# Seven block products in place of eight in the up projection of a retention and convolution layer

## What was changed

The weights of a group (`a` and `b`, each in two halves of the features) and `h` (two halves of the features by two halves of the tokens) are seen as 2 x 2 blocks. Groups 6 to 21, sixteen of 22, are computed from seven block products of four matmuls each instead of eight. Four sums of blocks of `h` (once in a stage) and four sums of weight blocks (once for two groups) are made by VectorE in bf16. The running sum `B` lives in a PSUM bank that ScalarE writes and matmuls add to; two dummy matmuls in a stage open these banks. ScalarE copies partial sums out of PSUM, VectorE adds two of them per group, and the product of the gate for the second token half goes to GpSimd. The buffers of the sums lie where the next stage's `xT` and carried states are loaded, so that these loads are issued after the first unit of the down projection instead of within the output projection. The first tile of the down projection is split in two parts, the first of them ahead of the last products.

```diff
+        HALF = TS // 2
+        xsum = [V3(SET[0], 4 * TS * i, 4, HALF, BF16) for i in range(4)]
+        wsum = [[V3(XR, 3072 + 6144 * p + 2048 * i, 4, 256, BF16) for i in range(3)] for p in range(2)]
+        tmp = [V3(XT, 4 * HALF * i, 1, HALF, F32) for i in range(8)]
...
+        def x_sums():
+            b11, b12, b21, b22 = [(hT((k, k + 4), c, c + HALF), hT.c((k, k + 4), c, c + HALF)) for k in (0, 4) for c in (0, HALF)]
+            t1, t2, t3, t4 = [(v((0, 4)), v.c()) for v in xsum]
+            return [lambda o=o, a=a, b=b: tt_op("dve", o[0], a[0], b[0], ALU.subtract, [a[1], b[1]], [o[1]])
+                    for o, a, b in ((t1, b12, b11), (t3, b22, b12), (t2, b22, t1), (t4, b21, t2))]
...
+        def seven(s, js, fills, tail):
...
+                def p1():
+                    v["A"] = bank()
+                    prod(v["A"], w_half(s, ("UA", jp), 0), hx(0, 0), ji, True)
+                    wdone(s, ("UA", jp))
+                    act(ps(B), f"P{B}", ps(v["A"]), f"P{v['A']}", AF.Copy)
+
+                def p5():
+                    v["F"] = bank()
+                    prod(v["F"], sw(0), sx(0), ji, True)
+
+                def p6():
+                    prod(B, sw(1), sx(1), ji, False)
+                    v["u2"] = new()
+                    act(v["u2"](0), v["u2"].c(), ps(B), f"P{B}", AF.Copy)
+
+                def p2():
+                    A = v["A"]
+                    prod(A, w_half(s, ("UA", jp), 1), hx(4, 0), ji, False)
+                    wdone(s, ("UA", jp))
+                    v["a1"] = new()
+                    act(v["a1"](0), v["a1"].c(), ps(A), f"P{A}", AF.Silu)
+                    rel(A)
+
+                def p7():
+                    prod(B, w_half(s, ("UB", jp), 0), sx(2), ji, False)
+                    wdone(s, ("UB", jp))
+                    v["u3"] = new()
+                    act(v["u3"](0), v["u3"].c(), ps(B), f"P{B}", AF.Copy)
+
+                def c22():
+                    tt_op("dve", v["u3"](0), ps(v["F"]), v["u3"](0), ALU.add, [f"P{v['F']}", v["u3"].c()], [v["u3"].c()])
+
+                def p4():
+                    prod(B, w_half(s, ("UB", jp), 1), sx(3), ji, False)
+                    wdone(s, ("UB", jp))
+                    tt_op("dve", z(0, 0, HALF), ps(B), v["a1"](0), ALU.mult, [f"P{B}", v["a1"].c()], [z.c(0, 0, HALF)])
+
+                def p3():
+                    F = v["F"]
+                    prod(F, sw(2), hx(4, HALF), ji, False)
+                    tt_op("dve", v["u2"](0), ps(F), v["u2"](0), ALU.add, [f"P{F}", v["u2"].c()], [v["u2"].c()])
+                    rel(F)
+                    act(v["u2"](0), v["u2"].c(), v["u2"](0), v["u2"].c(), AF.Silu)
+
+                def z2():
+                    tt_op("pool", z(0, HALF, TS), v["u3"](0), v["u2"](0), ALU.mult, [v["u3"].c(), v["u2"].c()], [z.c(0, HALF, TS)])
+                for off, fn in ((0, p1), (1, p5), (3, p6), (4, p2), (6, p7), (8, c22), (9, p4), (12, p3), (14, z2)):
+                    put(7 * n + off, fn)
...
             def prefetch():
-                if s + 1 < NST:
-                    load_xT(s + 1)
-                    load_Ss(s + 1, 0)
-                    if s == 0:
-                        S.dma("sp", "mask", [(maskt((4, 8)).rearrange("p a b -> p (a b)"), mask_d[:, 512:1024])], writes=[maskt.c((4, 8))])
+                if s == 0:
+                    S.dma("sp", "mask", [(maskt((4, 8)).rearrange("p a b -> p (a b)"), mask_d[:, 512:1024])], writes=[maskt.c((4, 8))])
...
+            q0 = NEARLY // 2
+            early = x_sums() + w_sums(s, q0) + w_sums(s, q0 + 1)
             for j in range(NEARLY):
                 run(ups[j, 1])
-                ln_apply(j, step=1)
-            load_ln(1)
-            for j in range(NEARLY, NJ):
-                run(ups[j, 0] + ups[j, 1])
-            run([unit_down(s, t, 0) for t in range(NT)])
+                run(early[2 * j:2 * j + 2])
+            js = list(range(NEARLY, NJ))
+            fills = []
+            for q in range(2, len(js) // 2):
+                fills += [(14 * q - 10 + 2 * i, fn) for i, fn in enumerate(w_sums(s, q0 + q))]
+            fills += [(14 * t + 10, lambda t=t: ln_apply(t, step=1)) for t in range(NT)]
+            fills.append((14 * NT, lambda: load_ln(1)))
+            d0 = first_down(s, 14)
+            seven(s, js, fills, [(7, d0[0])])
+            d0[1]()
+            if s + 1 < NST:
+                load_xT(s + 1)
+                load_Ss(s + 1, 0)
+            run([unit_down(s, t, 0) for t in range(1, NT)])
```

More of the change, by code:

```diff
@@ L967, in units_up, with tt_op @@
             return units
+        def tt_op(eng, o, a, b, op, rd, wr):
+            S.op(eng, lambda: (nc.vector if eng == "dve" else nc.gpsimd).tensor_tensor(out=o, in0=a, in1=b, op=op), reads=rd, writes=wr)
+        def x_sums():
[3 more added lines that the diff above has]
+                    for o, a, b in ((t1, b12, b11), (t3, b22, b12), (t2, b22, t1), (t4, b21, t2))]
@@ new lines, in w_half, with w_sums, at, go @@
+        def w_half(s, key, i):
+            o = wslot[s, key] * 4096 + 2048 * i
+            return WR.ap(o, 1024, BF16).rearrange("p (k n) -> p k n", k=4), WR.cells(o, 2048)
+        def w_sums(s, jp):
+            def at():
+                a = [w_half(s, ("UA", jp), i) for i in range(2)]
+                b = [w_half(s, ("UB", jp), i) for i in range(2)]
+                return a, b, [(v((0, 4)), v.c()) for v in wsum[jp % 2]]
+            def go(o, x, y, op):
+                tt_op("dve", o[0], x[0], y[0], op, [x[1], y[1]], [o[1]])
+            def s1():
+                a, b, w = at()
+                go(w[0], b[0], b[1], ALU.add)
+            def s2():
+                a, b, w = at()
+                go(w[1], w[0], a[0], ALU.subtract)
+            def s3():
+                a, b, w = at()
+                go(b[0], a[0], b[0], ALU.subtract)
+            def s4():
+                a, b, w = at()
+                go(w[2], a[1], w[1], ALU.subtract)
+            return [s1, s2, s3, s4]
@@ new lines, in seven, with put, new, prod @@
+        def seven(s, js, fills, tail):
+            at = {}
+            def put(slot, fn):
+                at.setdefault(slot, []).append(fn)
+            seeds = [bank() for _ in range(2)]
+            for b in seeds:
+                w, wcell = w_half(s, ("UA", js[0] // 2), 0)
+                S.pe([(lambda: nc.tensor.matmul(P[b][:, 0:HALF], w[:, 0, 0:128], hT(0, 0, HALF), start=True, stop=True, skip_group_check=True),
+                       [wcell, hT.c(0, 0, HALF)])], [f"P{b}"])
+            ntmp = [0]
+            def new():
+                ntmp[0] += 1
+                return tmp[ntmp[0] % 8]
+            def prod(b, w, x, ji, start):
+                cols = slice(ji * 128, ji * 128 + 128)
+                S.pe([(lambda k=k: nc.tensor.matmul(P[b][:, 0:HALF], w[0][:, k, cols], x[k][0], start=(start and k == 0), stop=(k == 3),
+                                                        skip_group_check=True),
+                       [w[1], x[k][1]]) for k in range(4)], [f"P{b}"])
+            def hx(k0, c):
+                return [(hT(k0 + k, c, c + HALF), hT.c(k0 + k, c, c + HALF)) for k in range(4)]
+            def sx(i):
+                return [(xsum[i](k), xsum[i].c(k)) for k in range(4)]
+            def act(o, oc, i, ic, func):
+                S.op("act", lambda: nc.scalar.activation(out=o, in_=i, func=func), reads=[ic], writes=[oc])
+            def one(n, j):
+                jp, ji = divmod(j, 2)
+                z = zT[j]
+                B = seeds[n % 2]
+                v = {}
+                def sw(i):
+                    return wsum[jp % 2][i]((0, 4)), wsum[jp % 2][i].c()
+                def ps(b):
+                    return P[b][:, 0:HALF]
+                def p1():
[38 more added lines that the diff above has]
+                    put(7 * n + off, fn)
+            for n, j in enumerate(js):
+                one(n, j)
+            for slot, fn in fills:
+                put(slot, fn)
+            base = 7 * (len(js) - 1)
+            for off, fn in tail:
+                put(base + off, fn)
+            for slot in sorted(at):
+                run(at[slot])
+            for b in seeds:
+                rel(b)
@@ L1032, in unit_down, with first_down, part, u @@
             return u
+        def first_down(s, cut):
+            tt = (0, 128)
+            hold = {}
+            def part(lo, hi):
+                def u():
+                    b = hold["b"] = hold.get("b", None) if lo else bank()
+                    S.pe([(lambda j=j, key=key: nc.tensor.matmul(P[b][:, :], zT[j](0, *tt), wv(s, key, 4)[:, j % 4, :], start=(j == 0), stop=(j == NJ - 1)),
+                           [wc_(s, key), zT[j].c(0, *tt)]) for j, key in ((j, ("D", j // 4)) for j in range(lo, hi))], [f"P{b}"])
+                    if hi == NJ:
+                        S.op("dve", lambda: nc.vector.scalar_tensor_tensor(out=hh(0, 0, 512), in0=hh(0, 0, 512), scalar=ALPHA, in1=P[b][:, :],
```

(7 more changed lines are left out.)

## What the kernel has to compute

```python
h = layer_norm(DEEPNORM_ALPHA * x + m @ w_o, ln1_g, ln1_b)
a, b = jnp.split(h @ w_up, 2, axis=-1)          # w_up: 1024 x 5632, so a and b have 2816 columns each
y = layer_norm(DEEPNORM_ALPHA * h + (jax.nn.silu(a) * b) @ w_down, ln2_g, ln2_b)
```

## The kernel as it stood

| | before |
|---|---|
| two runs | 1599.23 us and 1695.29 us |
| profiled execution, its own time | 1605.04 us |
| span of the slowest core in it | 1604.0 us |
| spans of the 8 cores | 1588.3 to 1604.0 us |
| TensorE busy | 1565.5 us (98% of the span) |
| VectorE, ScalarE, GpSimd busy | 826.2, 426.1, 257.3 us |
| mean granted TensorE clock, by core | 0.996 to 0.999 |

### Its profile

How to read it: one execution, slowest core, us unless ns; L and a number is a source line. 1 busy time by engine, 2 the same in 40 slices (tenths; PEclk the granted TensorE clock), 3 DMA queues, 4 the chain that set the end, 5 groups by cost and what they waited for, 6 DMA issues and landing times.

```text
span 1604.0 us, 27177 instructions; the slowest of 8 cores (1588.3 to 1604.0 us)
## 1 busy us (share of the span) xinstructions
PE 1565.5 (98%) x9118; PEld 865.7 (54%) x9118; DVE 826.2 (52%) x1528; ACT 426.1 (27%) x857; POOL 257.3 (16%) x468
## 2 busy tenths in 40 slices
PE   5999999999999999999999999999999799999997
PEld 2555566655664455556665566445555456556654
DVE  3566672257223756678326722375667732473226
ACT  1555511112110055551111211005555111121100
POOL 2122210112001222221011200122222010021101
PEclk9999999999999999999999999999999999999999
DMA  9955696579963599969656996369999995478521
GB/s 188 165 97 93 98 205 101 82 126 161 169 105 54 123 200 194 128 121 203 105 85 121 156 167 105 54 127 199 183 134 84 157 178 112 80 131 158 104 42 79
DMA packets 87782, 207.45 MB, mean 129 GB/s; under 512 B 32992, under 2 KB 34656, under 8 KB 87648
## 3 DMA queue, kind: packets, MB, share of 16 engines
q0 software_dynamic: 40752, 149.70, 59.3%
q1 hardware_dynamic: 46320, 54.96, 16.4%
q10 hardware_dynamic: 576, 1.05, 0.3%
HBM read 329.11 MB, written 19.96 MB: 218 GB/s over the span
## 4 chain that ended last, share of the span: by engine, by line
PE 94%; DMA 2%; issue 1%; DVE 1%; POOL 1%; DVEq 0%; ACTq 0%; POOLq 0%; SPq 0%
PE P L954 21%; PE P L554 15%; PE P L755 12%; PE P L834 12%; PE P L1013 9%; PE P L856 8%; PE P L519 7%; PE P L920 4%; PE P L708 2%; PE P L642 2%; PE P L638 1%; DMA sb_cst<-cs 1%; DMA sb_W<-wb 1%; POOL sb_stat L892 1%; PE P L602 1%
## 5 line engine op out<-in xcount | busy, mean ns | idle before, releaser
L954 PE MATMUL P<-sb_R,sb_W 128*128 128x384 bf16 x2112 | 345.6, 326 | 0.0
L954 PEld LDWEIGHTS P<-sb_R,sb_W 128*128 128x128 bf16 x2112 | 206.3, 98 | 136.0
L188 POOL DMA_DIRECT2D sb_W<-wb x278 | 152.7, 554 | 770.0 <-PE P L954 283.0
L554 PE MATMUL P<-sb_W,sb_xT 128*128 128x512 bf16 x1104 | 255.0, 379 | 0.0
L755 PE MATMUL P<-sb_xT,sb_W 128*128 128x384 bf16 x1152 | 198.5, 328 | 10.5 <-issue 10.5
L554 PEld LDWEIGHTS P<-sb_W,sb_xT 128*128 128x128 bf16 x1104 | 106.7, 98 | 125.2 <-issue 2.8
L519 PE MATMUL P<-sb_xT,sb_W 128*128 128x384 bf16 x768 | 142.5, 331 | 17.9 <-ACT sb_xT L1054 15.9
L755 PEld LDWEIGHTS P<-sb_xT,sb_W 128*128 128x128 bf16 x1152 | 112.2, 98 | 87.1 <-issue 14.0
L849 DVE TENSOR_TENSOR sb_scr<-P,sb_scr 128x384 f32<-128x384 f32 x96 | 53.4, 557 | 193.0 <-PE P L856 162.4
L959 ACT ACTIVATE sb_scr<-P 128x384 f32<-128x384 f32 x132 | 64.7, 490 | 265.4 <-PE P L954 253.5
L834 PE MATMUL P<-sb_xT,sb_W 128*128 128x384 bf16 x768 | 133.1, 326 | 0.0
(11 more groups left out here) (97 smaller groups left out, 1651.9 us busy)
## 6 DMA issues: line engine op xcount, KB each, us to landing
sb_W<-wb POOLq DMA_DIRECT2D x278, 512.0 KB, 10.7
sb_xres<-xp SPq DMA_DIRECT2D x16, 512.0 KB, 14.0
sb_xres<-sret SPq DMA_DIRECT2D x16, 512.0 KB, 15.1
ss_o<-sb_xres SPq DMA_DIRECT2D x16, 512.0 KB, 21.5
yp<-sb_RA SPq DMA_DIRECT2D x15, 512.0 KB, 4.4
sb_lnp<-lnp SPq DMA_DIRECT2D x12, 512.0 KB, 11.4
sb_xT<-xT POOLq DMA_DIRECT2D x5, 768.0 KB, 14.1
sb_cst<-cs SPq DMA_DIRECT2D x6, 384.0 KB, 9.9
```

The costliest lines, as they stand in the source:

```text
L188: (self.E[q].dma_start_transpose if turn else self.E[q].dma_start)(out=o, in_=i).then_inc(self.dsem[key], 16)
L554: S.pe([(lambda kc=kc: nc.tensor.matmul(P[b][:, :], xtile(s, kc, t), ws[kc // 4][:, kc % 4, :], start=(kc == 0), stop=(kc == 7)), [wc_(s, ...
L954: S.pe([(lambda kc=kc: nc.tensor.matmul(P[b][:, 0:n], w[:, kc, ji * 128:ji * 128 + 128], hT(kc, c0, c0 + n), start=(kc == 0), stop=(kc == 7)),
```

## Expected

TensorE was taken to bound the up projection; 30.4 us of removed matmuls less 11 us given back (9 for waits, some 2 for the late load) made 19 us off 1599, so 1580 us, range 1566 to 1600.

## Measured

The changed kernel takes 1577.64 us (median of 12 runs, 1574.02 to 1610.55) against 1595.07 us for the kernel before (median of 10). By the ratio that is 19.6 us; the two medians differ by 17.4. A few executions of either kernel, at a lower granted clock on one die, lie far above the others, and the ratio leaves them out.

What follows compares the result with a forecast made beforehand.

Steps and rivals of the forecast that it cites:

- The main cause, removed matmuls: Up projection on TensorE: 192 matmuls dropped and 6 dummies added, 186 x 0.164 = 30.4 us saved, all on the path setting the end.
- The chain that gives some of it back: Block products: where a layer norm pass precedes VectorE's sum after p3, TensorE waits about 0.5 us, 18 times, 9 us.
- The chain goes on over ScalarE: Before p4: p3, VectorE sum, silu, copy of p7, about 1.8 us with some waits, against three slots of 0.65 us.
- The late load of the next stage's input: Loading the next stage's input later was expected to give back some 2 us.
- VectorE's load: Per group, beside 4.6 us of TensorE: three passes, two weight sums and some layer norm work, at most 4.9 us.
- The rival of the forecast: VectorE falls behind in every group; each of 48 waits about 1 us for its PSUM bank, costing 48 us: 1617 us.

## Afterwards

### Why the prediction was right, and what it had wrong

The forecast was 1580 us, a little faster and within 2%; the kernel took 1577.64 against 1595.07 us, a ratio of 0.9877.

- **The main cause, removed matmuls: right.** The kernel became faster because TensorE, which had no idle time in the up projection, has 186 matmuls fewer, worth 186 x 0.164 = 30.4 us. The count fell by exactly 186. From the output projection to the second tile of the down projection the three stages together lost 19.4 us, which is those 30.4 us less 11.0 us of gaps between products. With most of the gaps taken out (below) the kernel took 1566.69 us, 28 us less than before.
- **The chain that gives some of it back: right in place, 2 us short in total, wrong in its parts.** The forecast said that a layer norm pass ahead of VectorE's addition after the product p3 would make TensorE wait 18 times for 0.5 us, 9 us in all. From start to start 11.0 us were lost in three stages. But the large gap is 0.38 us in its plain form and comes five times in a stage, not six, because the pass alone does no harm: VectorE has 1.95 us between the ends of p4 and p3, and its product, the pass and a weight sum of 0.68 us ahead of it together take 2.26 us. Without the sum they fit. With the pass two slots later in the queue 5.7 us of the 11.0 went, with most of the weight sums left out 7.4 us. The rest is gaps of 0.13 us in every second group, for which the forecast allowed nothing (0.9 us in the second stage), and 0.63 us at the start of each stage, where two groups are not yet interleaved.
- **The chain goes on over ScalarE: right.** The forecast named addition, silu, copy of p7, p4. With the silu issued one product later the gaps ahead of p4 went, and five of 0.33 us a stage ahead of p6 took their place, where p1's copy stood behind the same silu; 4.0 of the 11.0 us went. That it was not more comes from a step that was not foreseen: the later silu made GpSimd's product later, a weight sum on VectorE was held behind it and took 1.53 us, and the addition came 1.90 us after p3's start in place of 1.30. With the silu and the pass both moved, 8.9 of the 11.0 us went, and what is left is nearly all in the first group of a stage. So the large gaps come from one late addition that three engines, each working in order, hand on.
- **The late load of the next stage's input: wrong.** 2 us were set aside for it. From the second tile of the down projection to the next output projection it is 367.8 us before and 367.7 after, so it costs nothing.
- **The gaps of 0.13 us: not foreseen.** In a group without a late addition, the copy of p7 ends 0.13 us before p4 is due. p4 follows it after 0.14 us where it has one semaphore wait and after 0.26 us where it has two, the second for a weight block that landed long before. With most weight sums left out the second wait went in six of the seven groups and the gap with it; with the silu later the copy ended 0.3 us earlier, and the gap went with both waits in place.
- **VectorE's load: too high, and not the point.** The weight sums were bounded by 1.28 us each and took 0.68 to 0.74 us. The rival of the forecast, VectorE falling behind in every group at about 1 us each, for 1617 us, did not come true: it is busy for 64% of the stretch, and with the gating product given back to it as well, 27 us more work, the kernel took 1577.68 us.
- **Moving the gating product to GpSimd** thus brought nothing that could be measured.

That the forecast gave back 11 us and 11.0 us were lost is luck: it had 2 us too much for the load and 2 us too little for the gaps. Its starting point was 1599 us, where the longer series has 1595.

### What to carry to other kernels

When an engine is at 100%, work taken from it is worth its full time, but look at the queue of each helper in program order: an operation of 1.3 us that fits its slack alone does not fit behind another of 0.7 us, and its lateness passes through every engine that works in order. Moving such filler behind the operation that someone waits for, at no cost in work, was worth more here (5.7 us in the stages) than taking 27 us of work off that engine at a place where it idled (0.6 us). Then look at what the move brings together: the silu one product later took away the gaps it was meant for, and brought a sum on VectorE and a product on GpSimd to the same moment, which made five others. Read gaps from start to start of the matmuls, since the modelled end of one hides the first 0.16 us of each gap from the busy time.

### What the runs showed of the hardware that was not expected

A bf16 sum on VectorE that starts just behind a product on GpSimd waits for nearly the whole of it. With the silu one product later and the layer norm pass behind the addition, the third weight sum started 0.01 us after the product and took 1.53 us, where it takes 0.68 us alone:

```profile
938.97 0.99 POOL L974 TENSOR_TENSOR sb_ub<-sb_xT 128x384 bf16<-128x384 f32 x1 [2.72 <-ACT sb_xT L1041]
938.98 1.53 DVE L974 TENSOR_TENSOR sb_W<-sb_W 128x1024 bf16<-128x1024 bf16 x1
```

It ended 0.55 us after the product's end (939.96 to 940.51), so that all but 0.13 us of its 0.68 us came behind the product. With the layer norm pass moved alone it was the other way round: VectorE's pass came first and kept its time, and GpSimd's product took 1.28 us in place of 0.99:

```profile
944.88 1.27 DVE L906 SCALAR_TENSOR_TENSOR sb_RA<-sb_RA,sb_stat,sb_lnp 128x1024 f32<-128x1024 f32 x1
...
945.73 1.28 POOL L974 TENSOR_TENSOR sb_mT<-sb_xT 128x384 bf16<-128x384 f32 x1 [0.94 <-ACT sb_xT L1041]
...
946.07 0.55 DVE L974 TENSOR_TENSOR sb_xT<-P,sb_xT 128x384 f32<-128x384 f32 x1
```

The addition at 946.07, with one operand in PSUM, was not held back by the product that ran beside it. The Trainium skill's page "SBUF — State Buffer", section "SBUF: two separate sides", says that VectorE, with two inputs in SBUF, and GpSimd take a shared pair of ports for a whole instruction and that whichever starts second is blocked until the first is done; both pairs of rows agree but for 0.13 us (in the second pair GpSimd's product ended 0.86 us after VectorE's pass and takes 0.99 us alone). With the gating product on VectorE the third weight sum took 0.68 us, in the change 0.74. In the two kernels shown here none of this reached TensorE, as the held sum had slack behind it. With the silu moved alone it did: the layer norm pass was still ahead of the addition, which came 0.60 us later than in the change, and five gaps of 0.33 us a stage followed. In the change itself the third sum is held by 0.06 us and starts the run of work without a pause that ends in the late addition, so up to 0.06 us of each gap of 0.38 us may be from it (an estimate from the two durations). What is also of note: GpSimd took 0.99 us for the product that VectorE did in 0.56 us.
